# The low parts of every second half of a slab move from GpSimd to VectorE

### Which function is being tuned?

```python
# first block
proj = rmsnorm(h, norm1_w) @ w_in                   # 1024 -> 6672 columns
out_a = hgrn2_mixer(...)                            # gated linear recurrence, 8 heads
out_b = mamba2_mixer(...)                           # state space mixer, 16 heads
h = h + concatenate([out_a, out_b]) @ w_out         # 2048 -> 1024
h = h + conv_glu_ffn(rmsnorm(h, norm2_w), ffn_w_up, ffn_conv_w, ffn_conv_b, ffn_w_down)
x = rmsnorm(h, final_norm_w)
# second block
proj = rms_norm(x, g_mix) @ w_in_2                  # attention, short convolution, memory attention, gates
merged = gates[0] * y_att + gates[1] * y_conv + gates[2] * y_mem
x = x + merged @ w_o_2
h = rms_norm(x, g_ffn_2)
up = causal_dwconv_2(h @ w_up_2, conv_w_ffn_2)      # 1024 -> 2 * 2816, 3 taps along the tokens
gate, val = split(up, 2)
x = x + (silu(gate) * val) @ w_down_2               # 2816 -> 1024
return rms_norm(x, g_final_2)
```

### Which lines change?

The low part becomes a stage of its own in the list, right behind the split for the first halves and one tick later for the second halves of slabs 1 and up. VectorE makes the low parts of all second halves (and both of slabs 0 and 1), GpSimd those of the first halves from slab 2 on. Loads and matmuls wait for the engine that made the half in question.

```diff
@@ -184,6 +184,11 @@
     return slabs
 
 
+def low_engine(n, half):
+
+    return "vector" if n < 2 or half == 1 else "pool"
+
+
 def plan(slabs):
 
     order, made = [], set()
@@ -233,6 +238,12 @@
             if half == 1 and n == upto - 1 and not whole:
                 return
             put("split", n, half)
+            if low_engine(n, half) == "pool":
+                put("low", n, half)
+            elif n == 0:
+                put("low", n, half)
+            else:
+                later(("low", n, half), 1)
             primed[1] += 1
 
     def run(count, hook=None, early=None):
@@ -643,7 +654,9 @@
     def of(stage):
         kind, at = stage[0], stage[1:]
         if kind == "split":
-            return {"high": 1, ("low" if at[0] >= 2 else "low_first"): 1}
+            return {"high": 1}
+        if kind == "low":
+            return {"low_" + low_engine(*at): 1}
         if kind == "mm":
             return {"tile": 1} if at[2] == slabs[at[0]].nk - 1 else {}
         if kind == "read":
@@ -884,6 +897,9 @@
         def evicted(kind, arg):
             return at("evict", "read", *tile_of[kind, arg])
 
+        def lowered(n, half):
+            return at("low_" + low_engine(n, half), "low", n, half)
+
         def tile_done(n, i):
             return at("tile", "mm", n, i, slabs[n].nk - 1)
 
@@ -1013,7 +1029,8 @@
                     old = s.n - NRAW
                     if old >= 0:
                         sp.wait_ge(*at("high", "split", old, 1))
-                        sp.wait_ge(*at("low" if old >= 2 else "low_first", "split", old, 1))
+                        for half in range(2):
+                            sp.wait_ge(*lowered(old, half))
                     for c0, w, src, p0, p1 in s.pieces:
                         engine.dma_start(view(raw[s.n % NRAW], s)[p0:p1, :, c0:c0 + w], src
                                          ).then_inc(L["raw%d" % (s.n % NRAW)], 16)
@@ -1056,7 +1073,7 @@
                     mm(o, hi[:, k, c0:c0 + m], x1, begin, False)
                     pe.wait_ge(*low_there)
                     mm(o, hi[:, k, c0:c0 + m], x2, False, False)
-                    pe.wait_ge(*at("low" if n >= 2 else "low_first", "split", n, half))
+                    pe.wait_ge(*lowered(n, half))
                     ins = mm(o, lo[:, k, c0:c0 + m], x1, False, end)
                     if k == s.nk - 1:
                         ins.then_inc(S["tile"])
@@ -1563,11 +1580,12 @@
             ts(bgate, bgate, 0.5, MUL).then_inc(S["lb_v"])
             for stage in order:
                 kind, a = stage[0], stage[1:]
-                if kind == "split" and a[0] <= 1:
+                if kind == "low" and low_engine(*a) == "vector":
                     n, half = a
                     c = half_of(slabs[n], half)
-                    v.wait_ge(*at("high", *stage))
-                    tt(w_low[n][:, c], raw[n][:, c], w_high[n][:, c].bitcast(F), SUB).then_inc(S["low_first"])
+                    v.wait_ge(*at("high", "split", n, half))
+                    tt(w_low[n % NSPLIT][:, c], raw[n % NRAW][:, c], w_high[n % NSPLIT][:, c].bitcast(F), SUB
+                       ).then_inc(S["low_vector"])
                 elif kind == "part":
                     name, k = a
                     T, gain = NORMS[name][:2]
@@ -2008,7 +2026,6 @@
 
         def gpsimd_program(engine):
             pool = Engine(engine)
-            started = False
             for stage in order:
                 kind, a = stage[0], stage[1:]
                 if kind == "square" and a[0] == "n1":
@@ -2017,16 +2034,15 @@
                     if k >= 1 + NSQ:
                         pool.wait_ge(*square_free("n1", k))
                     engine.tensor_tensor(square_to("n1", k), H[:, k, :], H[:, k, :], MUL).then_inc(S["square_g"])
-                elif kind == "split" and a[0] >= 2:
-                    if not started:
-                        started = True
-                        for t in (kinv[:], kend[:], v_[:], score[0][:], score[1][:], mpad[:, 0, 0:3], mpad[:, 1, 0:3]):
-                            engine.memset(t, 0.0).then_inc(S["zeros"])
-                    n = a[0]
-                    c = half_of(slabs[n], a[1])
-                    pool.wait_ge(*at("high", *stage))
+                elif kind == "split" and a == (2, 0):
+                    for t in (kinv[:], kend[:], v_[:], score[0][:], score[1][:], mpad[:, 0, 0:3], mpad[:, 1, 0:3]):
+                        engine.memset(t, 0.0).then_inc(S["zeros"])
+                elif kind == "low" and low_engine(*a) == "pool":
+                    n, half = a
+                    c = half_of(slabs[n], half)
+                    pool.wait_ge(*at("high", "split", n, half))
                     engine.tensor_tensor(w_low[n % NSPLIT][:, c], raw[n % NRAW][:, c], w_high[n % NSPLIT][:, c].bitcast(F), SUB
-                                         ).then_inc(S["low"])
+                                         ).then_inc(S["low_pool"])
                 elif kind == "square" and a[0] == "g":
                     k = a[1]
                     if 0 < k < KD - 1:
```

### What did one profiled run look like?

How to read it: one execution, slowest core, us unless ns; L and a number is a source line. 1 busy time by engine, 2 the same in 40 slices (tenths; PEclk the granted TensorE clock), 3 DMA queues, 4 the chain that set the end, 5 groups by cost and what they waited for, 6 DMA issues and landing times.

```text
span 1136.0 us, 18092 instructions
## 1 busy us (share of the span) xinstructions
PE 982.9 (87%) x7302; PEld 906.3 (80%) x7302; DVE 760.9 (67%) x1237; ACT 542.1 (48%) x920; POOL 664.2 (58%) x322
## 2 busy tenths in 40 slices
PE   5699999979888898887889798899996897878896
PEld 4699999867776897777789688788996897777796
DVE  5855666778774588888883568644358588888712
ACT  5345664544444554444455543355434634444442
POOL 6445444544443666656578766456557666566792
PEclk9899999999898999999999899999998899999999
DMA  9332333232231543443446654544254434434451
GB/s 295 112 112 75 112 112 108 81 109 75 75 111 54 172 146 117 143 137 124 130 140 191 152 136 117 139 111 117 84 177 146 151 114 147 136 125 139 135 171 38
DMA packets 169427, 143.90 MB, mean 127 GB/s; under 512 B 15232, under 2 KB 167040, under 8 KB 169344
## 3 DMA queue, kind: packets, MB, share of 16 engines
q1 hardware_dynamic: 167840, 140.41, 40.2%
q10 hardware_dynamic: 1504, 2.33, 0.6%
HBM read 141.68 MB, written 1.05 MB: 126 GB/s over the span
## 4 chain that ended last, share of the span: by engine, by line
DVE 39%; PE 34%; ACT 17%; issue 7%; POOL 2%; DMA 0%; DVEq 0%; ACTq 0%; SPq 0%
PE bank L1030 33%; DVE ff_cv L1546 10%; ACT w_high L1283 7%; DVE ff_av L1540 6%; DVE AL L1540 4%; DVE m_cv L1546 2%; ACT L1283 2%; DVE ACC L1540 2%; ACT ff_cv L1283 2%; ACT AH L1283 2%; POOL w_low L2028 2%; DVE H L1546 1%; DVE sco L1546 1%; DVE MG L1540 1%; DVE hg_qdec L1540 1%
## 5 line engine op out<-in xcount | busy, mean ns | idle before, releaser
L2028 POOL TENSOR_TENSOR w_low<-w_raw,w_high 128x1024 fp32r<-128x1024 f32 (+3 forms) x270 | 639.5, 2393 | 398.8 <-ACT w_high L1283 398.5
L1030 PE MATMUL bank<-XH,w_high 128*128 128x256 f32 (+3 forms) x1480 | 447.4, 302 | 38.8 <-DVE ff_pad L1540 22.6
L1030 PE MATMUL bank<-XH,w_low 128*128 128x256 f32 (+3 forms) x1480 | 431.5, 292 | 26.5 <-POOL w_low L2028 23.5
L1030 PE MATMUL bank<-XL,w_high 128*128 128x256 f32 (+3 forms) x1480 | 426.0, 288 | 1.0 <-DVE XL L1546 0.9
L1030 PEld LDWEIGHTS bank<-XH,w_high 128*128 128x128 f32 (+1 forms) x1480 | 284.9, 192 | 59.4 <-DVE ff_pad L1540 30.5
L1030 PEld LDWEIGHTS bank<-XH,w_low 128*128 128x128 f32 (+1 forms) x1480 | 284.4, 192 | 37.0 <-POOL w_low L2028 33.2
L1283 ACT ACTIVATE w_high<-w_raw 128x1024 fp32r<-128x1024 f32 (+4 forms) x274 | 265.8, 1012 | 70.1 <-PE bank L1030 68.9
L1030 PEld LDWEIGHTS bank<-XL,w_high 128*128 128x128 f32 (+1 forms) x1480 | 285.1, 193 | 4.0 <-DVE XL L1546 2.3
L1546 DVE SCALAR_TENSOR_TENSOR ff_cv<-ff_pad,vec,ff_cv 128x258 f32<-128x258 f32 (+1 forms) x176 | 141.0, 801 | 48.4 <-ACT ff_cv L1283 44.2
L1030 PE MATMUL bank<-AH,w_low 128*128 128x256 f32 x352 | 100.9, 287 | 7.0 <-POOL w_low L2028 6.9
L1030 PE MATMUL bank<-AH,w_high 128*128 128x256 f32 x352 | 99.8, 284 | 3.0 <-DVE ff_pad L1540 2.9
(11 more groups left out here) (265 smaller groups left out, 1432.7 us busy)
## 6 DMA issues: line engine op xcount, KB each, us to landing
w_raw<-in_w_in SPq DMA_DIRECT2D x26, 1024.0 KB, 5.2
w_raw<-in_ffn_w_up SPq DMA_DIRECT2D x22, 1024.0 KB, 5.0
w_raw<-in_w_up SPq DMA_DIRECT2D x22, 1024.0 KB, 5.0
w_raw<-in_w_in SPq DMA_DIRECT2D x39, 512.0 KB, 5.1
w_raw<-in_w_out SPq DMA_DIRECT2D x8, 1024.0 KB, 5.1
w_raw<-in_ffn_w_down SPq DMA_DIRECT2D x8, 1024.0 KB, 5.2
w_raw<-in_w_down SPq DMA_DIRECT2D x8, 1024.0 KB, 5.1
w_raw<-in_w_o SPq DMA_DIRECT2D x4, 1024.0 KB, 5.1
```

The lines of the kernel that those rows point to most:

```text
L1030: return engine.matmul(o, lhsT, rhs, start=start, stop=stop, skip_group_check=True)
L2028: engine.tensor_tensor(w_low[n % NSPLIT][:, c], raw[n % NRAW][:, c], w_high[n % NSPLIT][:, c].bitcast(F), SUB).then_inc(S["low"])
```

### What were the times without the change?

| What | before |
|---|---|
| time, median of 3 runs | 1146.33 us (1139.22 to 1147.49) |
| the profiled execution: its time, its span | 1137.88 us, 1136.0 us |
| busy: PE, VectorE, ScalarE, GpSimd | 982.9, 760.9, 542.1, 664.2 us |
| of GpSimd's, the low parts (270 operations) | 639.5 us |
| the chain that ended last: DVE, PE, ACT, issue, POOL | 39%, 34%, 17%, 7%, 2% |
| 385 to 540 us (up-projection): busy VectorE, ScalarE, GpSimd | 123.43, 75.29, 96.96 us |
| mean granted clock of TensorE, share of full speed | 0.963 |

### What happened to the run time?

The kernel now needs 0.61% more time.

The changed kernel takes 1149.82 us (median of 20 runs, 1145.3 to 1158.07) against 1144.59 us before (1138.11 to 1147.49): the ratio is 1.0061, 95% interval 1.0038 to 1.0083. It is slower by a little, not faster. The profiled execution of before (1137.88 us) is one of the short ones, so the spans, 1136.0 and 1148.0 us, lie further apart than the medians.

What follows compares the result with a forecast made beforehand. VectorE was taken to set the pace in the feed-forward up-projections, with TensorE waiting for it or for low parts. The terms summed as 1146 - 6 - 11 + 5 = 1134 us, range 1105 to 1163 us.

Steps and rivals of the forecast that it cites:

- VectorE sets the pace of the up-projections, and its operations are held up while GpSimd works on a low part: Up-projections of both feed-forward stages: VectorE busy 123.4 of 155 us, its operations stretched 3.0 us a slab by GpSimd.
- Taking one of two operations away gives half of VectorE's hold-up of 3.0 us a slab back, 1.5 us: Up-projection slabs: with one of GpSimd's two operations gone, VectorE was expected to regain half its stretch, 1.5 us a slab.
- The change adds 1.21 us a slab to VectorE, which is left 0.3 us better: Up-projection slabs: one added 128x1024 subtraction costs VectorE 1.21 us, leaving it 0.3 us a slab better.
- Of that gain perhaps half shows, 6 us: Up-projections: VectorE's gain of 13 us over 44 slabs was expected to show by perhaps half, 6 us.
- A third of TensorE's 33.7 us of waiting for low parts comes back, 11 us: TensorE: second low parts no longer queue behind the first on GpSimd, returning 11 of 33.7 us of waiting.
- In the stages with long VectorE chains the added work gives back some 5 us: Heads, scan, attention: some 90 slabs add up to 1.2 us each to VectorE, costing some 5 us.
- The strongest way to slower: VectorE's subtraction waits in fixed order, delaying evictions 0.7 us in 44 slabs, to about 1165 us; slower by over 1%: 0.25.

### Why was the prediction wrong?

The main cause: the change is two large terms that cancel. Taking GpSimd's second subtraction out of the kernel before, and adding nothing, brought it from 1146.3 to 1017.1 us. The added subtraction on VectorE then cost 132.7 us more (1149.8 - 1017.1). It cost so much because of its place in VectorE's order, right behind the split of its half: there VectorE comes before ScalarE's copy is done, waits 0.88 us in a feed-forward slab, and then meets the operation that GpSimd began 0.9 us earlier, so that it takes 2.57 us where it takes 1.23 us without GpSimd. With GpSimd's remaining subtraction cut to one of its 1024 columns the changed kernel took 1033.8 us; with VectorE's subtraction moved three steps further down the order, and nothing else changed, it took 1090.5 us; with both it took 1005.0 us. The later place alone thus gave back 59 of the 133 us; at it, GpSimd's operation still meets the subtraction in about half of the slabs and the product ff_av in others.

Point by point:

- *VectorE sets the pace of the up-projections, and its operations are held up while GpSimd works on a low part.* Right. With the second GpSimd operation cut, VectorE's work unchanged, two slabs went from 15.83 to 12.42 us. The Trainium skill, "SBUF — State Buffer", section "Who interferes with whom", says that a VectorE instruction with two SBUF inputs contends with a GpSimd instruction that reads SBUF, that the contention is an exclusive lock, and that the order of issue decides who blocks. By that rule the subtraction should end about its own length after GpSimd's; the trace agrees (GpSimd ends at 442.00 us, VectorE 1.09 us later at 443.09 us, and it takes 1.23 us alone).
- *Taking one of two operations away gives half of VectorE's hold-up of 3.0 us a slab back, 1.5 us.* Nearly right in size for the cut alone: VectorE's operations got 1.8 us a slab shorter and the slab 1.7 us (15.83 - 12.42, over two). With the change as made, all 3.0 us left these operations, and the hold-up moved into the added subtraction.
- *The change adds 1.21 us a slab to VectorE, which is left 0.3 us better.* This step failed the most, and by an estimate it decided the sign. 1.21 us is the price of the operation alone; at its place it costs 3.45 us (2.57 + 0.88). Even net of the hold-up that it takes over from ff_av, it made each feed-forward slab 1.72 us longer than in the kernel with the second half cut (15.86 - 12.42, over two). That is as much as the cut had gained, so nothing was left: two slabs took 15.83 us before and 15.86 us after. At 1.21 us a slab, 44 slabs would have been 22 us shorter (44 x 0.51).
- *Of that gain perhaps half shows, 6 us.* The two stages with the up-projections became 1.3 and 0.7 us longer instead. A saving there shows in full and not by half: with the second operation cut and nothing added these stages were 75 us shorter (37.5 and 37.8 us, 1.7 us for each of 44 slabs), since VectorE and ScalarE wait on each other in a ring. The other stages were 45 us shorter.
- *A third of TensorE's 33.7 us of waiting for low parts comes back, 11 us.* This step failed too. More of this waiting went, 28.8 us, but it brought no time: TensorE's waits for ff_pad evictions, which stand behind the subtraction in VectorE's order, rose by 26.6 us. Where VectorE sets the pace, as the prediction itself says, a wait of TensorE that ends sooner turns into another.
- *In the stages with long VectorE chains the added work gives back some 5 us.* Too small: heads and scan took 8.0 us more than before, attention and the branch products 8.0 us more, while the two down-projections took 6.1 us less. In attention the added work cost 24.4 us against the kernel with the second half cut (247.8 - 223.4), where the cut had gained 16.4 us. With the change kept to the feed-forward slabs this stage took 239.4 us, as before (239.8), and the whole kernel 1136.8 us.
- *The strongest way to slower: the subtraction waits for ScalarE, then for GpSimd's first half, and holds up the evictions by another 0.7 us, to 1165 us.* This is what happened, at 2.2 us a slab and not 0.7 us (0.88 of waiting and 1.34 of being held up). It ended at 1150 and not later because the other operations got back 3.0 us of hold-up and not 1.5 us. That the time lies inside the range is largely luck: the price of the subtraction and the relief of the others were both put too low, by 2.2 and 1.5 us a slab.

The Trainium skill, "Perfetto Trace Analysis", section "Optimizing Scalar/DVE Operations", warns that moving work between VectorE and GpSimd might not help, since they share an SBUF read port. The change as measured agrees (1.0061 of the time before); the same split with VectorE's half three steps later does not (0.9539).

What stays open: the 45 us outside the up-projections were not taken apart. The runs cut GpSimd's work away and did not shift it in time, so how much a later start of GpSimd's half would save with all work in place was not measured.

### What carries over to other kernels?

Where two engines shut each other out, an operation that is moved between them has no price of its own: read in the timeline what the other engine will be doing when it gets there, and add the wait for its input in a queue that is served in order. Work that one producer releases in quick succession to two such engines collides again and again: here the subtraction took 2.57 us in slab after slab, 1.23 us alone, and some slack behind the producer was worth more (59 us) than the whole change. Ask, too, whether the second engine helps at all: with all low parts on VectorE and none on GpSimd the kernel took 1107.3 us, less than before and less than with the work shared as in this change, though more than with it shared and VectorE's half placed later (1090.5 us). When a change takes away and adds on the same engine, price each by itself and in its place: here 1.5 us off and 1.2 us on were forecast for a slab, and 1.7 us off and 1.7 us on came.

### What did the runs show of the hardware?

VectorE's evictions from PSUM were not held up by GpSimd: ff_pad, which reads one input from a bank and one from SBUF, takes 0.42 us before (GpSimd busy 58% of the span; at most 0.43 us) and after (30%). GpSimd was little slowed in turn: a low part takes it 2.39 us on average before and 2.38 us after.

The granted clock split two executions that were much alike up to there. The kernel with the change in the feed-forward slabs alone has the same order as the kernel before until well past this point (but for slab 1), and runs 0.8 us behind it. At about 217 us TensorE waits some 1.5 us for hg_state in both. By stretches (us; busy of PE, PEld, DVE, ACT, POOL; granted clock, DMA share, GB/s), before:

```profile
216.00:221.00 5.00, 4.35 (x35) 4.20 (x35) 3.04 (x9) 1.78 (x4) 0.21 (x1) 1.00 0.69 213
221.00:226.00 5.00, 5.00 (x38) 4.90 (x39) 2.85 (x2) 3.58 (x7) 4.70 (x2) 1.00 0.00 0
```

and with the change in the feed-forward slabs alone:

```profile
216.00:221.00 5.00, 3.56 (x17) 3.56 (x17) 3.38 (x9) 0.43 (x1) 0.48 (x1) 0.64 0.68 211
221.00:226.00 5.00, 5.00 (x23) 4.71 (x23) 2.28 (x2) 2.32 (x3) 2.11 (x1) 0.50 0.01 3
226.00:231.00 5.00, 5.00 (x23) 5.00 (x24) 0.88 (x2) 1.97 (x3) 2.77 (x2) 0.50 0.17 53
```

After the same wait the clock stayed at 2.4 GHz in one and fell to 1.2 GHz in the other, which got through 46 matmuls in ten busy microseconds. Some 30 us later its loads were 7.0 us behind (248.73 against 241.73 us), and the stage of heads and scan ended 8.3 us later (360.8 against 352.5 us). A difference of this size in one stage of one profile is no evidence about a change, unless the loads ahead of it moved as well, as they did after the change (214.05 against 204.86 us).
